# Four score blocks to a group at dilation 16, wider exp and mask instructions, and the first accumulator copy on VectorE

### What does this kernel compute?

```python
DILATED_CONFIGS = ((128, 1), (512, 4), (2048, 16))
# x is (BATCH 8, SEQ 4096, D_MODEL 1024), HEAD_DIM 64
def _prompt_layer(x, w_in, sinks, w_o, ln_g, ln_b):
    qa, ka, va, ga, qb, kb, vb, gb = _project(x, pos, w_in)
    parts = []
    for _, d in DILATED_CONFIGS:
        m, den, o = _band_partial(_dilate(qa[:, :, :, None], d), _dilate(ka, d), _dilate(va, d))
        parts.append((_undilate(m, b, s, d), _undilate(den, b, s, d), _undilate(o, b, s, d)))
    oa = _merge(parts)
    ...
    y = _output(x, oa, ob, ga, gb, w_o, ln_g, ln_b)

def _band_partial(q, k, v):      # 128-blocks, current and previous block
    ...
    sc = jnp.einsum('nbqhgd,nbkhd->nbhgqk', qb, kk) * (HEAD_DIM ** -0.5)
    dist = BAND + qi - ki
    valid = (dist >= 0) & (dist <= BAND) & (kpos >= 0)
    ...
    o = jnp.einsum('nbhgqk,nbkhd->nbqhgd', p, vv).reshape(n, L, hk, g, dh)
```

### Which lines change?

At dilation 16 a group holds four blocks of 128 columns, side by side in the bank, and gets one exponential per head and one mask multiplication over both heads, whose mask operand is a broadcast view of `mask2`. At the other dilations a group that isn't full merges adjacent columns into one exponential per head and one mask instruction per head. The copy of the first dilation into the accumulator goes from ScalarE to VectorE.

```diff
-                    groups = [subs[m0:m0 + 2] for m0 in range(0, len(subs), 2)]
+                    packed = (d == 16)
+                    gsz = 4 if packed else 2
+                    groups = [subs[m0:m0 + gsz] for m0 in range(0, len(subs), gsz)]
+                    for _g in groups:
+                        for i_, u_ in enumerate(_g):
+                            u_["col"] = i_ * 128 if packed else i_ * 256 + u_["c0"]
...
-                                    banks[sbk[h]][:, i * 256 + u["c0"]: i * 256 + u["c0"] + u["nq"]],
+                                    banks[sbk[h]][:, u["col"]: u["col"] + u["nq"]],
...
+                        elif packed:
+                            ncol = 128 * len(grp)
+                            for h in range(2):
+                                P.op("act", lambda e, sbk=sbk, h=h, ncol=ncol, sidx=sidx: e.activation(
+                                    out=pT[sidx][:, h * 512: h * 512 + ncol], in_=banks[sbk[h]][:, 0:ncol], func=AF.Exp, scale=0.125),
+                                    reads=[R_bank[sbk[h]]], writes=[R_pT[sidx]])
+                            types = [u["has_cur"] for u in grp]
+                            pv3 = pT[sidx][:, :].rearrange("p (h q) -> p h q", h=2)[:, :, 0:ncol]
+                            if all(types):
+                                n_ = len(grp)
+                                pvv = pv3.rearrange("p h (n c) -> p h n c", c=128)
+                                mvv = mask2[:, 0:128].unsqueeze(1).unsqueeze(1).broadcast_to([128, 2, n_, 128])
+                            else:
...
+                                mvv = mask2[:, 128:384].unsqueeze(1).unsqueeze(1).broadcast_to([128, 2, n_, 256])
+                            P.op("dve", lambda e, pvv=pvv, mvv=mvv: e.tensor_tensor(out=pvv, in0=pvv, in1=mvv, op=ALU.mult),
+                                 reads=[R_const], writes=[R_pT[sidx]])
                         else:
+                            iv = []
                             for i, u in enumerate(grp):
-                                lo = i * 256 + u["c0"]
+                                lo = u["col"]
+                                if iv and iv[-1][1] == lo:
+                                    iv[-1][1] = lo + u["nq"]
+                                else:
+                                    iv.append([lo, lo + u["nq"]])
...
+                            for v in views:
                                 for h in range(2):
-                                    P.op("act", lambda e, sbk=sbk, h=h, lo=lo, u=u, sidx=sidx: e.activation(
-                                        out=pT[sidx][:, h * 512 + lo: h * 512 + lo + u["nq"]], in_=banks[sbk[h]][:, lo:lo + u["nq"]],
-                                        func=AF.Exp, scale=0.125),
+                                    P.op("act", lambda e, sbk=sbk, h=h, v=v, sidx=sidx: e.activation(
+                                        out=v(pT[sidx][:, h * 512:(h + 1) * 512]), in_=v(banks[sbk[h]][:, :]), func=AF.Exp, scale=0.125),
                                         reads=[R_bank[sbk[h]]], writes=[R_pT[sidx]])
...
+                            for v in views:
+                                for h in range(2):
+                                    P.op("dve", lambda e, h=h, v=v, sidx=sidx: e.tensor_tensor(
+                                        out=v(pT[sidx][:, h * 512:(h + 1) * 512]), in0=v(pT[sidx][:, h * 512:(h + 1) * 512]),
+                                        in1=v(mask2[:, h * 512:(h + 1) * 512]), op=ALU.mult),
+                                        reads=[R_const], writes=[R_pT[sidx]])
...
-                                base = h * 512 + i * 256
+                                base = h * 512 + u["col"]
...
-                                        pieces.append((qi + 1, 1, 128))
+                                        pieces.append((qi + 1, 1, 128 if u["has_cur"] else 0))
...
                                     if di == 0:
-                                        P.op("act", lambda e, dst=dst, src=src: e.copy(out=dst, in_=src), reads=[R_bank[ub]], writes=[R_acc[h]])
+                                        P.op("dve", lambda e, dst=dst, src=src: e.tensor_copy(out=dst, in_=src), reads=[R_bank[ub]], writes=[R_acc[h]])
```

More of the change, by code:

```diff
@@ L754, in stage_a @@
                         sidx = sidx2[1]
-                        full = (len(grp) == 2 and all(u["nq"] == 256 for u in grp))
+                        full = (not packed and len(grp) == 2 and all(u["nq"] == 256 for u in grp))
                         for i, u in enumerate(grp):
@@ L769, in stage_a @@
                                  reads=[R_const], writes=[R_pT[sidx]])
+                        elif packed:
[11 more added lines that the diff above has]
+                            else:
+                                assert types == [False, True] * (len(grp) // 2) and len(grp) % 2 == 0, types
+                                n_ = len(grp) // 2
+                                pvv = pv3.rearrange("p h (n c) -> p h n c", c=256)
+                                mvv = mask2[:, 128:384].unsqueeze(1).unsqueeze(1).broadcast_to([128, 2, n_, 256])
+                            P.op("dve", lambda e, pvv=pvv, mvv=mvv: e.tensor_tensor(out=pvv, in0=pvv, in1=mvv, op=ALU.mult),
+                                 reads=[R_const], writes=[R_pT[sidx]])
@@ L770, in stage_a, with cols @@
                         else:
+                            iv = []
                             for i, u in enumerate(grp):
-                                lo = i * 256 + u["c0"]
+                                lo = u["col"]
[3 more added lines that the diff above has]
+                                    iv.append([lo, lo + u["nq"]])
+                            if len(iv) == 2 and (iv[0][1] - iv[0][0]) == (iv[1][1] - iv[1][0]):
+                                w_ = iv[0][1] - iv[0][0]
+                                st_ = iv[1][0] - iv[0][0]
+                                def cols(ap2, lo=iv[0][0], w_=w_, st_=st_):
+                                    a = ap2[:, lo:lo + st_ * 2] if lo + st_ * 2 <= ap2.shape[1] else None
+                                    if a is not None:
+                                        return a.rearrange("p (t c) -> p t c", t=2)[:, :, 0:w_]
+                                    return None
+                                views = [cols]
+                            else:
+                                views = [(lambda ap2, lo=lo_, hi=hi_: ap2[:, lo:hi]) for (lo_, hi_) in iv]
@@ L773, in stage_a @@
+                            ok = all(v(mask2[:, 0:512]) is not None for v in views)
+                            if not ok:
+                                views = [(lambda ap2, lo=lo_, hi=hi_: ap2[:, lo:hi]) for (lo_, hi_) in iv]
+                            for v in views:
                                 for h in range(2):
-                                    P.op("act", lambda e, sbk=sbk, h=h, lo=lo, u=u, sidx=sidx: e.activation(
-                                        out=pT[sidx][:, h * 512 + lo: h * 512 + lo + u["nq"]], in_=banks[sbk[h]][:, lo:lo + u["nq"]],
-                                        func=AF.Exp, scale=0.125),
+                                    P.op("act", lambda e, sbk=sbk, h=h, v=v, sidx=sidx: e.activation(
+                                        out=v(pT[sidx][:, h * 512:(h + 1) * 512]), in_=v(banks[sbk[h]][:, :]), func=AF.Exp, scale=0.125),
```

### What does the profiler show before the change?

The page is one execution under the profiler, slowest core; times in us unless marked ns, Lnnn a source line. Parts: engine busy times, 40 slices in busy tenths (PEclk is TensorE's granted clock), DMA queues, the critical chain, the costliest instruction groups (busy, mean ns, idle before and its releaser), DMA issues.

```text
span 2342.3 us, 25123 instructions; the slowest of 8 cores (2320.4 to 2342.3 us)
## 1 busy us (share of the span) xinstructions
PE 1471.3 (63%) x6560; PEld 624.1 (27%) x6560; DVE 908.1 (39%) x1698; ACT 749.5 (32%) x1660; POOL 257.1 (11%) x178
## 2 busy tenths in 40 slices
PE   1335637675778756775678756786674745744774
PEld 0001103322333233332333323332221312211332
DVE  0245623222653145522644135622422314223575
ACT  0122111113562155412563145511613406123232
POOL 1000010000000000000000000000100100001699
PEclk9555558897557956597557865588687776865998
DMA  6998125400001000010001000020020020003576
GB/s 82 172 220 218 48 38 136 109 25 17 1 1 35 26 8 1 10 36 23 1 1 30 25 14 1 1 40 23 7 43 21 8 46 10 21 16 62 156 221 190
DMA packets 62089, 125.62 MB, mean 54 GB/s; under 512 B 10512, under 2 KB 31784, under 8 KB 61952
## 3 DMA queue, kind: packets, MB, share of 16 engines
q1 hardware_dynamic: 39408, 91.18, 13.2%
q0 software_dynamic: 22544, 32.84, 9.1%
HBM read 127.97 MB, written 25.44 MB: 65 GB/s over the span
## 4 chain that ended last, share of the span: by engine, by line
DMA 32%; PE 21%; DVE 17%; issue 11%; ACT 11%; POOL 4%; SPq 3%; DVEq 1%; ACTq 1%; POOLq 0%
DMA scr<-scr 9%; DMA scr<-c_CC 7%; DMA scr<-c_SS 7%; PE ps L856 5%; ACT scr L774 4%; PE ps L804 4%; DMA scr<-ca 3%; PE ps L670 3%; DVE scr L825 3%; PE ps L567 2%; PE ps L758 2%; POOL scr L297 2%; SPq L254 2%; ACT scr L765 2%; DVE scr L685 2%
## 5 line engine op out<-in xcount | busy, mean ns | idle before, releaser
L670 PE MATMUL ps<-xT_sb,scr 128*128 128x512 bf16 x1344 | 348.1, 426 | 117.6 <-DVE scr L685 98.3
L804 PE MATMUL ps<-scr 128*66 128x128 bf16 (+1 forms) x1296 | 225.9, 322 | 107.9 <-DVE scr L782 56.6
L758 PE MATMUL ps<-scr 64*128 64x256 bf16 (+1 forms) x1200 | 190.7, 378 | 131.8 <-DMA scr<-scr 88.1
L683 DVE TENSOR_TENSOR scr<-ps,scr 64x512 f32<-64x512 f32 x64 | 43.7, 682 | 586.7 <-DMA scr<-c_SS 525.9
L670 PE MATMUL ps<-xT_sb,mixT 128*128 128x512 bf16 x832 | 213.2, 423 | 58.2 <-DVE scr L685 57.9
L863 POOL TENSOR_TENSOR mixT<-scr,mixT 128x512 bf16<-128x512 f32 x64 | 73.7, 1151 | 1562.9 <-DVE scr L861 1542.8
L670 PEld LDWEIGHTS ps<-xT_sb,scr 128*128 128x128 bf16 x1344 | 141.8, 107 | 327.9 <-issue 207.5
L774 ACT ACTIVATE scr<-ps 128x128 bf16<-128x128 f32 (+1 forms) x624 | 175.0, 293 | 96.0 <-PE ps L758 47.1
L804 PEld LDWEIGHTS ps<-scr 128*66 128x66 bf16 x1296 | 137.9, 147 | 216.1 <-issue 208.3
L765 ACT ACTIVATE scr<-ps 128x512 bf16<-128x512 f32 x288 | 167.8, 597 | 30.4 <-PE ps L758 12.4
L856 PE MATMUL ps<-scr,sel 2*128 2x512 f32 x128 | 119.9, 1088 | 68.3 <-ACT scr L849 66.8
(11 more groups left out here) (108 smaller groups left out, 1442.7 us busy)
## 6 DMA issues: line engine op xcount, KB each, us to landing
scr<-ca SPq DMA_DIRECT2D x48, 512.0 KB, 9.1
scr<-x SPq DMA_DIRECT2D x32, 512.0 KB, 5.2
y<-scr SPq DMA_DIRECT2D x32, 512.0 KB, 3.7
xT_sb<-xT POOLq DMA_DIRECT2D x16, 512.0 KB, 10.2
pkva<-scr SPq DMA_DIRECT2D x16, 512.0 KB, 2.6
scr<-c_CC SPq DMA_DIRECT2D x64, 128.0 KB, 2.8
scr<-c_SS SPq DMA_DIRECT2D x64, 128.0 KB, 2.8
scr<-wc POOLq DMA_DIRECT2D x5, 1280.0 KB, 11.1
```

The costliest lines, as they stand in the source:

```text
L670: P.op("pe", lambda e, kc=kc, bk=bk, ci=ci, wb=wb, tsl=tsl: e.matmul(banks[bk][:, :], lhsT=wb[:, kc, ci * 128:(ci + 1) * 128], rhs=xT[:, k ...
L758: P.op("pe", lambda e, sbk=sbk, h=h, i=i, u=u, d=d: e.matmul(banks[sbk[h]][:, i * 256 + u["c0"]: i * 256 + u["c0"] + u["nq"]], lhsT=stride ...
L804: P.op("pe", lambda e, ub=ub, q0=q0, nqb=nqb, poff=poff, slot=slot, h=h, sidx=sidx, base=base, fresh=fresh: e.matmul(banks[ub][0:66, (q0 % ...
```

### What were the times without the change?

| | |
|---|---|
| time, median of 3 runs (lowest, highest) | 2345.2 us (2338.41, 2355.7) |
| the profiled execution: its time, its span | 2343.91 us, 2342.3 us |
| cores, shortest and longest span | 2320.4 us, 2342.3 us |
| TensorE, matmuls | 1471.3 us busy, 63% |
| VectorE | 908.1 us, 39% |
| ScalarE | 749.5 us, 32% |
| GpSimd | 257.1 us, 11% |
| chain that ended last | DMA 32%, PE 21%, DVE 17%, issue 11%, ACT 11% |
| projections (L670), two groups | 348.1 and 213.2 us of TensorE |
| values (L804), scores (L758) | 225.9 and 190.7 us of TensorE |
| a VectorE copy of 128x512 f32 from PSUM (L676) | 692 ns |

### What was predicted before the run?

The prediction took ScalarE to set the pace where the change acts. Packing 28 us, merged exponentials 10 and accumulator copies 20 sum to 58, less 8 gives 50 us saved: 2295 us, range 2262 to 2328.

### Faster or slower?

The kernel now needs 3.2% less time.

The changed kernel takes 2266.3 us (median of 10 runs, 2262.7 to 2276.7) against 2343.5 us (10 runs, 2338.4 to 2355.7): ratio 0.9675, 95% interval 0.9656 to 0.9693, or 76 us (72 to 81) less. The forecast was 2295 us, from 2262 to 2328; the measured time lies 4 us above its lower end.

The account below looks back on a forecast made before the run.

Parts of the forecast that it names:

- ScalarE set the pace at dilation 16: Dilation-16 stretches: 384 short exponentials at 0.32 us, 123 us on ScalarE, become 96 wide ones, 60 us; four pairs save 28.
- The second-half stretch: Dilation 16, second half: TensorE takes over, its 19.26 us plus gaps put the 26 us stretch near 21.5, 4.5 a pair.
- Hand-over latency of the larger groups: Deduction of 8 us from the 58 us sum, for this latency and for in-order waits on VectorE.
- The first-half stretch: Dilation 16, first half: VectorE's additions and masks, about 11.5 us, limit the saving to an estimated 2.5 us.
- The masks: Dilation 16, first half: four masks of 0.692 us counted on VectorE beside eight additions of 1.051 us.
- The accumulator copies: Sixteen dilation-1 stretches: copies leave ScalarE, VectorE rises to about 11.6 us; 1.3 us saved each, 20 us together.
- the case for a slower kernel: Moved copies cost VectorE 1.05 us, masks come late, broadcast masks cost double: about 2375 us; slower by over 1%: chance 0.04.
- Merging the odd groups: Dilation 4: four exponential instructions become two, about 0.45 us less in eight groups a pair, partly hidden: 10 us.

### Why was the prediction right in direction and low by a third?

The kernel got 76 us faster, where 50 had been forecast (2295 us, and 2266 came, 4 us inside the range of 2262 to 2328). The main cause of the outcome is the packing at dilation 16, four blocks to a group with one exponential per head and one mask: alone it takes 41 us off (ratio 0.9824, 0.9788 to 0.9860). The accumulator copy on VectorE alone takes off 20 us (0.9913), merging the odd groups' exponentials at the other dilations alone 15 us (0.9935). The three sum to 76, as the whole change, though each is known to 5 to 8 us only. The sizes of the terms were less sound than the total: a gain at dilation 16 that was forecast 12.5 us too small, and a deduction of 8 us that had no ground.

**ScalarE set the pace at dilation 16: right for the steady run, and shown.** The step said that 384 exponentials of 128 columns, at 0.32 us each, bound the stretches, and that wide ones would hand the pace to TensorE in the second half. With the packed groups kept but the exponentials at 128 columns again, the kernel took 2314 us, no better than the 2308 that the other two parts give by themselves (2343 less 20 and 15). The 64 exponentials of a second half then ran without a gap for 22.14 us, and eight blocks took 5.5 us, where they had taken 6.15 before the change and took 4.17 with wide exponentials. The whole stretches were 21.3 us in the first half and 30.5 in the second, against 19.2 and 30.1 before the change and 16.4 and 22.8 after it: larger groups of short exponentials lose at the head of a stretch more than they gain behind it. In the whole change TensorE waits for masks 0.5 us in a second-half stretch, where it had waited 4.5.

The forecast did not ask what made a short exponential of 278 ns cost 0.32 us. The kernel lets each exponential wait for the one before it when both write the same `pT` buffer: those follow at 0.37 us, and one into another buffer at 0.17. By these start times a part of what packing gains is the loss of the waits, and not of instructions as such. At 0.17 us each the 16 exponentials of eight blocks would take 2.8 us, an estimate, and VectorE's 4.8 would be the longest. Short exponentials without the waits are a rival to a part of packing that was not tried.

The lengths of single instructions show the price of short ones. An exponential took 278 ns at 128 columns, 383 at 256 and 598 at 512: 0.83 ns a column, and 171 ns whatever the width. The Trainium skill, page "ScalarE: Activation LUTs", section "What ACT_TABLE_LOAD costs", gives 186 ns plus 0.833 ns a column for an instruction with immediate scale and bias. The slope agrees, and the fixed part here is 15 ns lower.

**The second-half stretch: the term that was mis-sized.** The forecast was 26 us going to 21.5, 4.5 us a pair. It was 30.1 going to 22.8, 7.3 us a pair, 29 us in four pairs instead of 18: 11 of the missing 26 us. The starting length was the larger error: the 26 us came from a window that ended at 705 us, while the stretch runs from 678.3 to 708.3. The 21.5 were TensorE's 19.26 us of busy time plus gaps. That busy time (19.84 us in the whole stretch) fell to 16.96 with the change, but the stretch has a head and a tail in which TensorE mostly waits: 4.4 us alone pass from the last pair of additions to the next stage.

Within the stretch the rate of 0.32 us an exponential was read where they ran dense. Behind an accumulator addition pair, 2 us of VectorE, the masks came late, then the values, then the scores, and ScalarE stood for 0.9 us, twice in a stretch. Eight blocks took 6.15 us there, of which 16 exponentials were 5.21. After the change they take 4.17.

**"Hand-over latency of the larger groups": wrong in sign.** The forecast took 8 us off the gain for it. With packed groups of two blocks, with exponentials of 256 columns and one mask to a group, the kernel took 2276 us, some 11 us more than with groups of four; the second-half stretch was 25.7 us against 22.8. So the larger groups gave something: about half by having more blocks in flight while the additions run, half with TensorE changing less often between scores and values (1.17 us against 1.04 for the scores and values of two blocks). The waits on VectorE that the deduction also named are inside the stretches measured here, and nothing was left to take off. The first half did not care (16.5 and 16.4 us).

**The first-half stretch: right.** VectorE's additions, which nothing removes, were to limit the gain to 2.5 us a pair; it was 2.8. After the change six of the eight additions run without a gap for 5.56 us, and TensorE waits for them. (The forecast's terms, eight additions of 1.051 us and four masks of 0.692, sum to 11.2 us and not to its 11.5.)

**The masks: priced right, their weight underrated.** The forecast counted masks in the first half only. With four masks to a packed group instead of one, the kernel took about 22 us more, and both stretches grew, by 2.0 and 2.4 us a pair: VectorE then needs 4.73 us for the masks and additions of eight blocks, which exceeds TensorE's 4.17. Packing wins the full amount because it shortens both engines' work: for eight blocks ScalarE goes from 5.21 to 2.6 us and VectorE from about 4.8 to 3.4, both to below TensorE. A mask multiplication took 292 ns at 256 columns, 426 at 512, 691 at 1024, again about 160 ns whatever the width. The Trainium skill, page "VectorE: DVE Perf Modes", section "The TRN2 errata", says that VectorE and ScalarE instructions with a source in SBUF are slower than the architectural specification "by a fixed cost per instruction, not by a constant factor". It puts VectorE's measured fixed term at about 150 cycles; at the 0.96 GHz of its table that is 156 ns, an estimate. These rows agree.

**The accumulator copies: right in sum, partly by luck.** The forecast was 20 us, all from the sixteen dilation-1 stretches; alone the move measured 20 us (15 to 26). Only about 13 us came in those stretches. Another 4 came in the transposes right behind them, whose own copies on ScalarE no longer stand behind the accumulator's; the forecast had not seen these. It also took its stretch from 15.70 to "about 14" and counted 1.3 us for that, where its own figures give 1.7. With the copy and the merging together, the dilation-1 stretches of mixer A fell by 1.6 us each. A copy costs VectorE 679 ns, near the 0.7 us assumed. Neither the 1.05 us copy nor the dear broadcast mask, on which the case for a slower kernel rested, came about: 679 ns, and 691 ns against 689.

**Merging the odd groups: 10 us forecast, 15 measured alone (10 to 20).** Dilation 4 gave the 9 us that were meant. The rest came from the edge groups at dilation 1 and in mixer B, which the forecast had left out.

Summed up: 11 us in the second-half stretch, 8 from the deduction that should not have been made, about 5 from the edge groups of dilation 1 and mixer B, and some 2 spread over the rest make up the 26 us between 50 and 76.

### What carries over to other kernels?

In a chain of small instructions over several engines, write down for one period what each engine needs (here for eight blocks at dilation 16 in groups of two, with short exponentials and masks: ScalarE 5.2 us, VectorE 4.8, TensorE 4.7). Widening the instructions of one engine pays only down to the next in that list, so widen those of every engine that stands above the one you cannot shorten. Ask also why an instruction starts later than its own length allows: here each exponential waited for the one before it in the same buffer. Read the period from one recurring event to the same event later, not from the dense part between two stalls, and take the ends of a stretch from the first and the last instruction of the stage. Long work that comes once in several groups (the 2 us of additions) stalled the masks, values and scores behind it until more blocks were in flight.

### What did the runs show of the hardware that was not expected?

- A mask operand read through a broadcast view with stride 0 in two dimensions cost nothing extra: 691 ns against 689 for 1024 columns.
- TensorE needed 2.08 us for eight score and eight value matmuls (four blocks) in turns of eight, and 2.34 (two times 1.17) in turns of four, at the same granted clock of 0.50.
- Exponentials of the same form and length (278 ns) started 0.37 us apart when both wrote one `pT` buffer, where the kernel lets each wait for the one before it, and 0.17 us apart when the second wrote another buffer, so that the two overlapped by 0.1 us. In groups of four such exponentials that gave one every 0.322 us (36 in 11.60 us), in groups of eight one every 0.346 us (64 in 22.14 us).
